# Key blocks split in the attention, one product at the choices, and four of a turn's eight one-hots scaled by ScalarE

**Trace summary.** How to read it: one execution, slowest core, us unless ns; L and a number is a source line. 1 busy time by engine, 2 the same in 40 slices (tenths; PEclk the granted TensorE clock), 3 DMA queues, 4 the chain that set the end, 5 groups by cost and what they waited for, 6 DMA issues and landing times.

```text
span 1802.7 us, 27572 instructions
## 1 busy us (share of the span) xinstructions
PE 1714.2 (95%) x8865; PEld 1411.8 (78%) x8865; DVE 1549.6 (86%) x3230; ACT 714.6 (40%) x1189; POOL 1071.4 (59%) x776
## 2 busy tenths in 40 slices
PE   5998989999889999989999999999999999999997
PEld 5884654666477877668988898898889889888986
DVE  3318642499987988979999999999999999999999
ACT  5315640223144434334344334434443433444443
POOL 0004000035464764668887888888888888888883
PEclk9999999999889999999999999999999999999999
DMA  8122112433144546499999999999999999999997
GB/s 326 47 68 98 45 74 103 132 126 112 54 161 150 207 160 209 140 407 413 418 416 418 418 416 418 417 418 417 418 417 416 418 417 418 417 418 418 416 418 300
DMA packets 174412, 526.45 MB, mean 292 GB/s; under 512 B 18672, under 2 KB 56624, under 8 KB 170384
## 3 DMA queue, kind: packets, MB, share of 16 engines
q0 software_dynamic: 73728, 268.47, 36.7%
q1 hardware_dynamic: 75856, 232.05, 33.3%
q10 hardware_dynamic: 24768, 25.17, 4.0%
HBM read 491.63 MB, written 33.98 MB: 292 GB/s over the span
## 4 chain that ended last, share of the span: by engine, by line
DVE 33%; PE 25%; issue 16%; POOL 13%; DMA 6%; ACT 5%; POOLq 1%; DVEq 0%; ACTq 0%; SPq 0%
DVE ubuf L1865 8%; POOL ubuf L707 7%; POOL vbuf L707 6%; DMA ubuf<-in_peer_u,ix 5%; PE ps L1300 4%; DVE x2Y L1886 4%; PE ps L1404 4%; PE ps L1347 3%; DVE ul L1477 3%; DVE x2Y L1890 3%; PE ps L1269 2%; PE ps L1100 2%; PE ps L1102 2%; PE ps L1101 2%; ACT ga L1047 1%
## 5 line engine op out<-in xcount | busy, mean ns | idle before, releaser
L707 POOL DMA_INDIRECT ubuf<-in_peer_u,ix x256 | 430.9, 1683 | 111.1 <-issue 100.3
L707 POOL DMA_INDIRECT vbuf<-in_peer_v,ix x256 | 370.0, 1445 | 78.1 <-issue 78.1
L1865 DVE SCALAR_TENSOR_TENSOR ubuf<-ubuf,h2Y 128x1024 f32<-128x1024 f32 x256 | 303.4, 1223 | 3.4 <-DMA ubuf<-in_peer_u,ix 3.4
L1451 PE MATMUL ps<-hh,uh 128*128 128x384 f32 x896 | 301.1, 336 | 4.3 <-DVE hl L1477 4.3
L1452 PE MATMUL ps<-hl,uh 128*128 128x384 f32 x896 | 301.9, 337 | 0.0
L1433 PE MATMUL ps<-vh,acth 128*128 128x512 f32 x768 | 243.2, 397 | 7.5 <-DVE actl L1477 7.3
L1433 PE MATMUL ps<-vl,acth 128*128 128x512 f32 x768 | 241.0, 395 | 0.0
L1433 PE MATMUL ps<-vh,actl 128*128 128x512 f32 x768 | 240.8, 394 | 0.0
L1451 PEld LDWEIGHTS ps<-hh,uh 128*128 128x128 f32 x896 | 169.0, 189 | 9.8 <-issue 4.9
L1455 PE MATMUL ps<-hh,ul 128*128 128x384 f32 x896 | 175.1, 337 | 0.0
L1452 PEld LDWEIGHTS ps<-hl,uh 128*128 128x128 f32 x896 | 168.9, 188 | 4.8
(11 more groups left out here) (364 smaller groups left out, 2992.5 us busy)
## 6 DMA issues: line engine op xcount, KB each, us to landing
vb<-in_peer_v SPq DMA_DIRECT2D x129, 512.0 KB, 6.6
ub<-in_peer_uT SPq DMA_DIRECT2D x113, 512.0 KB, 7.0
gbuf<-gate_matrix SPq DMA_DIRECT2D x68, 384.0 KB
gate_matrix<-stage ACTq DMA_DIRECT2D x12, 2048.0 KB, 8.6
wpqX<-in_wpq SPq DMA_DIRECT2D x8, 1024.0 KB, 5.2
wpqY<-in_wpq SPq DMA_DIRECT2D x8, 1024.0 KB, 5.5
ua<-in_peer_uT SPq DMA_DIRECT2D x16, 512.0 KB, 4.4
w_oX<-in_w_o SPq DMA_DIRECT2D x4, 1024.0 KB, 7.8
```

What stands on the lines that cost most here:

```text
L707: nc.gpsimd.indirect_dma_start(out=dst[slot][:, e, :], out_offset=None, in_=t_in[table], in_offset=bass.IndirectOffsetOnAxis(ix[:, group, ...
L1451: mm(ps[:, 6 + slot, 0:NTD], uh[slot][:, k], hh[:, k], start=(k == 0), stop=False)
L1865: ins = V.scalar_tensor_tensor(out=ubuf[s][:, e], in0=ubuf[s][:, e], scalar=1.0, in1=row(h2Y), op0=ALU.mult, op1=ALU.mult, accum_out=dots[ ...
```

**Timings so far.**

| | before |
|---|---|
| median of three runs | 1805.95 us (1805.82 to 1806.9) |
| profiled execution | 1804.53 us |
| its span | 1802.7 us |
| PE busy | 1714.2 us (95%) |
| DVE busy | 1549.6 us (86%) |
| POOL busy | 1071.4 us (59%) |
| ACT busy | 714.6 us (40%) |
| DMA | 526.45 MB, 292 GB/s over the span |

**Reference program.**

```python
h2 = rmsnorm(x, g_ffn)
q = rmsnorm((h2 @ w_pq).reshape(T, 8, 256))           # 8 heads
s1, s2 = q[..., :128] @ sub_keys[0], q[..., 128:] @ sub_keys[1]
v1, i1 = top_k(s1, 16); v2, i2 = top_k(s2, 16)
sv, si = top_k((v1[:, None] + v2[None, :]).flatten(), 16)
e = i1[si // 16] * 128 + i2[si % 16]                  # one of 128 * 128 experts
g = softmax(sv)
a = einsum('tkd,td->tk', peer_u[e], h2)               # chosen experts' keys times the token
y = einsum('tk,tkd->td', gelu(a) * g, peer_v[e])      # their values, weighted
```

**Change tried.** There are five parts.

1. The keys' blocks of the sixteen first products are split ahead of time. In steps 0 to 23 of the attention SP loads a block, ACT rounds it (`round_piece`), DVE subtracts (`low_part`), SP stores both parts to DRAM. `multiply_ahead` loads both parts and makes three fp32r matmuls with `hh` and `hl` in place of one f32 matmul with `h2T`.
2. The rounded `hh` and rest `hl` of the tokens are made earlier: `hh` in the first three heads' steps, `hl` by POOL ahead of the last decode, and no longer by DVE ahead of the loop.
3. `later` places one first product right at its start, before the first gates. The norm of the last tile comes after the first gates on DVE and ACT. The three transposes of the choices go to three PSUM banks and don't wait for a copy.
4. Of the eight first-key one-hots of a turn, four are formed plain by one DVE instruction and multiplied by the gates by four ACT instructions; DVE makes two with the multiplication and POOL two, as before.
5. At the start the input and the weights are loaded, rounded and split in halves, in turn, and PE makes the first halves of four row tiles, then the second halves. The first ACT instruction, a small copy, comes before any load has landed.

The third tile of `x2` is kept in DRAM and loaded back, so that its place can hold the rests of the keys.

```diff
+PIECES = AHEAD
+SPLIT_SLOTS = 3
...
+        def piece_at(n):
+            p = 2 * (n // 3) + n % 3
+            return p if n % 3 < 2 and p < PIECES else None
...
             yield "start", 0
+            yield from one_ahead(1)
             yield from gates(2)
...
+            for p in range(PIECES + 2):
+                if p >= 2:
+                    sp.wait_ge(piece_rest, p - 1)
+                    sp.wait_ge(piece_stored, 32 * (p - 2))
+                    for half, parts in zip((piece_hi, piece_lo), key_parts):
+                        ld(parts[p - 2], half[(p - 2) % SPLIT_SLOTS][:].bitcast(F32)).then_inc(piece_stored, 16)
+                if p < PIECES:
+                    ld(piece[p % SPLIT_SLOTS][:], t_in["peer_uT"][STEPS * p]).then_inc(piece_loaded[p % 2], 16)
...
+                if pair == PH // 2 - 1:
+                    pool.wait_ge(pq_done, PH)
+                    for t in range(TD):
+                        cols = slice(t * P, (t + 1) * P)
+                        pool.wait_ge(hh_ready, t + 1)
+                        nc.gpsimd.tensor_tensor(hl[:, :, cols], GR[0].h2T[:, :, cols], hh[:, :, cols].bitcast(F32),
+                                                ALU.subtract).then_inc(hl_ready, 1)
                 second_keys(0, pair)
...
+            def scale_choices(k):
+                act.wait_ge(plain_ready, 2 * k + 1)
+                for j in range(4):
+                    tok = k * PART + j
+                    ins = A(asel[:, k % RING, j], asel[:, k % RING, j], ACT.Copy, scale=gT[:, tok:tok + 1])
+                ins.then_inc(asel_scaled, 1)
...
+            def round_piece(p):
+                s = p % SPLIT_SLOTS
+                act.wait_ge(piece_loaded[p % 2], 16 * (p // 2 + 1))
+                A(piece_hi[s][:], piece[s][:], ACT.Copy).then_inc(piece_rounded, 1)
...
             for stage_, x in later():
                 if stage_ == "gates":
-                    if x >= 1:
+                    if x < TURNS:
+                        scale_choices(x)
+                    if x == 0:
+                        root_norm(TD + 1)
+                    else:
                         evict(x - 1)
...
+            pe.wait_ge(wr_split_first, 1)
+            pe.wait_ge(h_split, KD // 2)
+            for n in range(4):
+                row_products(n, range(KD // 2))
+            pe.wait_ge(w_split, 1)
+            pe.wait_ge(h_split, KD)
+            for n in range(4):
+                row_products(n, range(KD // 2, KD)).then_inc(proj_done, 1)
+            for n in range(4, 23):
...
             def sum_gates(k):
-                pe.wait_ge(bsel_ready, k + 1)
+                pe.wait_ge(plain_ready, 2 * k + 2)
                 if k == 0:
                     pe.wait_ge(selT_copied, 3)
                 for half in range(2):
-                    pe.wait_ge(asel_ready, 2 * k + half + 1)
-                    if half == 1:
+                    if half == 0:
+                        pe.wait_ge(asel_scaled, k + 1)
+                    else:
+                        pe.wait_ge(asel_ready, k + 1)
                         pe.wait_ge(asel_pool, k + 1)
...
                 pe.wait_ge(ua_loaded[a % 2], 16 * (a // 2 + 1))
                 if a >= 1:
                     pe.wait_ge(ahead_copied, a if a < AHEAD - BEHIND else a - 1)
+                if a == 0:
+                    pe.wait_ge(hl_ready, TD)
                 for k in range(KD):
-                    last = mm(ahead_bank(a), ua[a % 2][:, k], GR[0].h2T[:, k], start=(k == 0), stop=(k == KD - 1))
+                    mm(ahead_bank(a), ua[a % 2][:, k], hh[:, k], start=(k == 0), stop=False)
+                    mm(ahead_bank(a), ua[a % 2][:, k], hl[:, k], start=False, stop=False)
+                pe.wait_ge(ual_loaded[rest_slot(a)], 16 * rest_count(a))
+                for k in range(KD):
+                    last = mm(ahead_bank(a), ual[rest_slot(a)][:, k], hh[:, k], start=False, stop=(k == KD - 1))
                 last.then_inc(ahead_done, 1)
...
+                half = [P, PART // 2, NK]
+                V.tensor_tensor(asel[:, q, 0:4], iota[:].unsqueeze(1).broadcast_to(half),
+                                i1T[:, first:first + 4].unsqueeze(2).broadcast_to(half), ALU.is_equal).then_inc(plain_ready, 1)
                 V.tensor_tensor(bsel[:, q], keys, i2T[:, first:first + PART].unsqueeze(2).broadcast_to(part),
-                                ALU.is_equal).then_inc(bsel_ready, 1)
-                for j in range(PART - 2):
+                                ALU.is_equal).then_inc(plain_ready, 1)
+                for j in range(4, PART - 2):
                     tok = first + j
                     ins = V.tensor_scalar(asel[:, q, j], iota[:], i1T[:, tok:tok + 1], gT[:, tok:tok + 1],
                                           ALU.is_equal, ALU.mult)
-                    if j in (3, PART - 3):
-                        ins.then_inc(asel_ready, 1)
+                ins.then_inc(asel_ready, 1)
```

More of the change, by code:

```diff
@@ L52 @@
 TURNS = NTD // PART
+PIECE = 1024
 LAST_ORDER = [*range(TD, T), *range(TD)]
@@ L236, in peer_step_kernel @@
         eidx = tile("eidx", [P, TG * SEL], U32)
+        piece = [tile(f"piece{k}", [P, PIECE], at="x2X", skip=8 * PIECE * k) for k in range(SPLIT_SLOTS)]
+        piece_lo = [tile(f"piece_lo{k}", [P, PIECE], F32R, at="x2X", skip=8 * PIECE * k) for k in range(SPLIT_SLOTS)]
+        piece_hi = [tile(f"piece_hi{k}", [P, PIECE], F32R, at="x2X", skip=8 * PIECE * k + 4 * PIECE) for k in range(SPLIT_SLOTS)]
         gT, i1T, i2T = (tile(n, [P, NTD], at="selT", skip=4 * NTD * k) for k, n in enumerate(("gT", "i1T", "i2T")))
@@ L258, in peer_step_kernel @@
         dots, gelu, wts = (tile(n, [P, PER, GROUP], at="dgw", skip=32 * (k + 1)) for k, n in enumerate(("dots", "gelu", "wts")))
-        ua = [tile(f"ua{k}", [P, KD, P], at=("ub0", "uh0")[k]) for k in range(2)]
+        ua = [tile(f"ua{k}", [P, KD, P], F32R, at=("ub0", "uh0")[k]) for k in range(2)]
+        ual = [tile("ual0", [P, KD, P], F32R, at="x2X", skip=8 * D), tile("ual1", [P, KD, P], F32R, at="wpqY1", skip=4 * D)]
+        x2_third = tile("x2_third", [P, D], at="wpqY1")
         aout, gah = tile("aout", [P, NTD]), tile("gah", [P, 2, NTD])
@@ L265, in peer_step_kernel @@
         ahead = nc.dram_tensor("first_products", [AHEAD, P, NTD], F32, kind="Internal").ap()
+        key_parts = [nc.dram_tensor(n, [AHEAD, P, D], F32, kind="Internal").ap() for n in ("keys_rounded", "keys_rests")]
+        third_rows = nc.dram_tensor("third_rows", [P, D], F32, kind="Internal").ap()
         ps = ctx.enter_context(nc.psum_tensor("ps", [P, 8, 512], F32))
@@ L271, in peer_step_kernel @@
             sem(n) for n in ("c_loaded", "wr_loaded", "wk_loaded", "wv_loaded", "wq_loaded", "wu_loaded"))
-        xs_loaded, rms_ready, rstd_ready, rdiag_ready, rstd_spread = (
-            sem(n) for n in ("xs_loaded", "rms_ready", "rstd_ready", "rdiag_ready", "rstd_spread"))
+        xs_loaded, rms_ready, rstd_ready, rstd_spread = (
+            sem(n) for n in ("xs_loaded", "rms_ready", "rstd_ready", "rstd_spread"))
         rstd_copied = sem("rstd_copied")
@@ L304, in peer_step_kernel @@
         hh_ready, hl_ready = sem("hh_ready"), sem("hl_ready")
+        piece_loaded, piece_stored = [sem("piece_loaded0"), sem("piece_loaded1")], sem("piece_stored")
+        piece_rounded, piece_rest = sem("piece_rounded"), sem("piece_rest")
+        third_moved = sem("third_moved")
+        ual_loaded = [sem("ual_loaded0"), sem("ual_loaded1")]
         gap_ready, gap_exp, topk_done = sem("gap_ready"), sem("gap_exp"), sem("topk_done")
         selT_done, selT_copied = sem("selT_done"), sem("selT_copied")
-        asel_ready, asel_pool, bsel_ready = (sem(n) for n in ("asel_ready", "asel_pool", "bsel_ready"))
+        asel_ready, asel_pool, plain_ready = (sem(n) for n in ("asel_ready", "asel_pool", "plain_ready"))
+        asel_scaled = sem("asel_scaled")
         sel_used, g_copied = sem("sel_used"), sem("g_copied")
@@ L325, in peer_step_kernel @@
             sem(n) for n in ("dots_done", "gelu_done", "wts_ready", "half_done", "acc_done"))
-        ss3_ready, rt4_ready, y_ready, y_stored = (
-            sem(n) for n in ("ss3_ready", "rt4_ready", "y_ready", "y_stored"))
+        y_ready, y_stored = sem("y_ready"), sem("y_stored")
         act_chain, dve_chain, pool_chain = sem("act_chain"), sem("dve_chain"), sem("pool_chain")
@@ L352, in probabilities, with rest_slot, rest_count @@
             return prob[:, (2 * n + x) % 6] if n < FIRST else probS[:, x]
+        def piece_at(n):
+            p = 2 * (n // 3) + n % 3
+            return p if n % 3 < 2 and p < PIECES else None
+        def rest_slot(a):
+            return 0 if a < AHEAD - BEHIND else (a - AHEAD + BEHIND) % 2
+        def rest_count(a):
+            return sum(rest_slot(e) == rest_slot(a) for e in range(a + 1))
         def late_query_cols(h):
@@ L443, in _ @@
             ld(gm[:], t_in["gm"]).then_inc(first_loaded, 16)
-            for n in range(2):
```

(97 more changed lines are left out.)

9 lines of the change are left out of this document (2 added, 7 removed).

**Outcome.** Run time went up by 1.4%.

The changed kernel takes 1832.63 us (median of 4 runs, 1828.59 to 1833.32) against 1806.43 us before (4 runs): a ratio of 1.0141, 95% interval 1.0128 to 1.0154, so it is 26 us slower. The profiled execution has a span of 1831.3 us, 28.6 us more than before.

A forecast was written before the change was run, and what follows sets the result against it. It took the kernel as one span of stages, each ended by another engine, with the 995 us loop unchanged. Terms -13 - 3 - 5 - 4 - 4 - 5 + 4 + 6 = -24, shaded to -21: 1785 us, range 1774 to 1798.

The forecast's parts named there:

- The attention: Attention: 16 roundings on ScalarE and 16 low parts on DVE, about 17 us each, mostly fit into spare time; +4 us.
- ACT's scalings of four one-hots: Gate stage: 192 small scalings, about 40 us of ScalarE beside 95 us of evictions, set the pace in back-to-back turns; +6 us.
- DVE's relief: Gate stage: 288 one-hots become 96 and 48 merged ones; where DVE ends the wait, some 5 us come back.
- The gains that stayed: Forecast terms for first products (-13, -3), one moved to the choices (-5), earlier sum_gates (-4) and start (-4).
- The first products as three fp32r matmuls each: Sixteen first products, 1.0 to 1.3 us less each: eleven in the gate stage -13 us, four behind it -3.
- The choices: Ahead of the gates: sum_gates begins some 4 us sooner, and one first product moves into TensorE's idle time, -5 us.
- The start: Kernel start: with half the input and weights split first, TensorE begins about 4 us sooner; -4 us.
- The strongest other side: Busy ScalarE and DVE stretch attention 15 us, scalings in series +40: 1827 us, near 1815 if overlapped; slower by over 0.2%: 0.06.

**Why the prediction was wrong.**

I forecast 1785 us, in 1774 to 1798; it took 1832.6, 26 us slower than before. The main cause is that the attention's engines stood waiting for key blocks that came by DMA more slowly than the attention went on. Two costs failed, one in kind and one in size, and the gains were too high as well.

**The attention, forecast as +4 us because "most fits": it cost 24.5, and this is the main cause.** The change has ACT round sixteen key blocks and DVE subtract in the attention's steps, with loads and stores around them. The forecast asked only whether ACT (42 of 67 us busy) and DVE (44 of 67) had room for 17 us more each. They had: with all of that work but three blocks loaded once, the kernel took 1808.9 us and the attention 98.5 us. It left out that each rounding waits for a block's load, that the load waits for the stores of the block three places back to land and for the subtraction of the block two back, and that all this stands in lists done in order. In the changed kernel ACT stood 25.6 us in all in front of roundings, with its exponentials behind it; the row maxima, PE's transposes and products followed late. With the same loads and stores and no rounding or subtraction the kernel took 1807.3 us, with one block split in place of sixteen 1809.0, against 1832.6 where all sixteen are loaded, split and stored. The transfers took 5.7 us per block, 5.0 without the interval that holds the output weights, and 4.9 even with no engine's work; the attention, with blocks that were there, rounded one every 4.1. Spreading the 3.5 MB of output weights out among the blocks changed little (1828.8 us); what they would save if they were not among the blocks is not settled, and the 14.9 us of their interval in place of 5.0 make about 10 us, by estimate.

The Trainium skill, *DMA: Bandwidth & Descriptors*, section "Queues, rings and completion order", says that on each DMA engine the descriptors of a ring are consumed in order. The trace agrees: a store of 512 KB issued right behind the 3.5 MB took 14.42 us to land, where the median of its kind is 4.0. The Trainium skill, same page, section "Rules for kernel authors", advises to issue the DMA early, compute, and wait on its semaphore late; here a block's load can be issued only behind the subtraction of the block two back, and the 25.6 us show that this was not early enough.

**ACT's scalings of four one-hots in each turn of the gate stage, forecast as about 40 us of ACT and +6 at the end: 59 us and 13.** The 0.2 us for one scaling came from no row of that form; the 188 in the gate stage have a mean of 391 ns, and four follow in 1.2 to 1.3 us. They stand ahead of two evictions of 1.09 us, so ACT's turn takes 3.1 us where PE's eight products of a turn take 1.8 to 2.0. Where turns follow back to back, ACT is the pace: PE's wait for it rose from 5.9 to 21.4 us. With the scalings back on DVE the kernel took 1819.4 us, 13.2 less, of which 9.2 lie in the gate stage; with that and one block split it took 1797.3.

The Trainium skill, *ScalarE: Activation LUTs*, section "What ACT_TABLE_LOAD costs", gives an ACTIVATE with immediate operands 186 ns + 0.833 ns per column, 93 ns more per pointer operand, and 93 ns of overlap back to back: an estimate by that page of 386 ns for 128 columns, and 293 ns in a row. The trace agrees, with 391 ns and four in 1.27 us.

**DVE's relief, forecast as 5 us: nothing.** DVE's busy time in the gate stage did fall, from 209 to 193 us. It was spent waiting for PE, 42.0 us in place of 26.6. The 5.31 us of six one-hots that stood on the chain at 663 us before were real, but the work came back to the same chain through ACT, which DVE's plain one-hots now have to pass before PE can use them.

**The gains that stayed, forecast as 29 us together (all but DVE's relief): 9.** That is what was left with one block split and the scalings back on DVE. They came out as follows.

**The first products as three fp32r matmuls each, forecast as 1.0 to 1.3 us less for one: right in size, but not at the end.** The eight-by-three fp32r matmuls of one take 4.2 us on PE (in the chain, 16 x 0.17 + 1.40) against 5.16. PE's busy time in the gate stage fell by 13 us (228.3 to 214.9), where 13 for eleven of them and 5 for the one moved had been forecast. But only a part reached the end: with the scalings undone the gate stage is 3.9 us shorter than before (240.5 to 236.6). There PE's busy time is 213.6 us and its idle time grew from 12.4 to 23.0: PE waits 4.1 us for the one-hots of the second turn, and 5.8, 2.8 and 2.9 us at three later turns where the trace shows no other engine that held it.

**The choices, forecast as the gate products (`sum_gates`) 4 us sooner and one first product in idle time: two thirds of it was given back.** From the choices' transposes to the first gate product it is 7.1 us in place of 10.3, with the first product done in between. But the norm of the last tile now stands behind the first turn on DVE, and PE then waited 4.4 us for the second turn's one-hots: to the second turn it is 14.5 us (518.1 to 532.6) in place of 15.6.

**The start, forecast as 4 us: 2.** PE does begin at 13.77 us in place of 18.27. It then waits for the next weights, whose rounding waits for their load; their rest is made at nearly the same time in both kernels. DVE before and after, start us and length us:

```profile
35.24 4.43 DVE L1477 TENSOR_TENSOR wk_lo<-wk,wk_hi 128x4096 fp32r<-128x4096 f32 x1 [6.93 <-ACT wk_hi L817]
```

```profile
34.99 4.42 DVE L1567 TENSOR_TENSOR wk_lo<-wk,wk_hi 128x4096 fp32r<-128x4096 f32 x1 [6.92 <-ACT wk_hi L871]
```

At the attention's start 2.0 us were left, and 3.4 to 3.8 in five of the other runs; in the sixth, with blocks loaded once, it began 0.8 us later than before, though ahead of it only one more block was loaded there. What makes the difference is not settled.

The strongest other side that was named had the right stages, but for the attention the wrong mechanism: busy engines, 15 us, and not engines that wait. Between the attention's end and the choices the changed kernel lost another 2.6 us. 1.4 of them stand in one DVE instruction ahead of the choices, which took 2.32 us in place of 0.96; GpSimd was still making `hl` then (482.85 to 489.81 us), which the change had moved there; that this is the reason is not shown, and the rest is not settled. Nor is how much of the attention's loss comes from TensorE's clock: the granted clock there was 0.90 of 2.4 GHz in the mean in place of 1.00, and PE's busy time for the same 689 instructions was 95.5 us in place of 84.5. PE stood 6.2 us until 211.8 us, for instance, and its granted clock was 0.50, the lower level of 1.2 GHz, from 212 to 217 us. The lower clock seems to follow from the waits, since the two runs that took them away had 1.00 and 0.98.

**What to carry to other kernels.**

Spare busy time on an engine is room for work only if that work's inputs are there when its place in the list comes; a side job that goes by DMA through load, two engines and store must be compared, as a round, with the time that the main work leaves per piece (here 5.7 against 4.1 us), and its instruction stands in front of the main work while it waits. Test work and transfers apart, each alone cost under 3 us here, together 24.5; and look at the pace of the transfers when they run alone, which was already too slow (4.9 us). When work moves from a loaded engine to an idle one, count its turn on the new engine, fixed costs included, against the pace of the engine that it feeds (3.1 against 2.0 us), and not against the stage's average.

**What the runs showed of the hardware.**

The DMA engines ran at 247 GB/s of loads and stores beside the attention, 0.68 of their time, and the attention took 97.3 us in place of 96.2; DVE's work in it took 63.0 us in place of 62.1, ACT's 61.8 in place of 61.0. Beside that much traffic a 512 KB store took 2.8 to 4.0 us to land in the median and a load of the same size 5.3. Four ACT scalings of 128x128 in a row took 1.27 us.
